# A one-step overflow loop, reordered last stores and identity products in TensorE's waits, in a hybrid decoder step

## The chip, the cores and the metric

One core of a Trainium2 chip runs the whole step as one program. The metric is the device time of one execution in microseconds. The engines are TensorE (PE; its weight loads are PEld), VectorE (DVE), ScalarE (ACT), GpSimd (POOL) and SyncE (SP); PEldq, ACTq, SPq and so on are their sequencers and queues in the rows.

## What is computed

One layer of a decoder, for 512 prompt tokens and 8 sample tokens, model width 1024, all in fp32:

```python
hp = modulate(xp, norm_mix_g[l], mp[0], mp[1])           # adaLN: RMSNorm * (1 + scale) + shift
q, k, v, qi, ki, wi, u, vg, ga, gb = project_inputs(hp, pos_p, w_in[l], ...)
attn_p = prompt_sparse_attention(q, k, v, qi, wi, ki)    # an indexer picks the keys of each query
gm_p = chunk_spatial_gating(u, vg, gm_spatial_w[l], gm_spatial_b[l])
xp = xp + mp[2] * merge_branches(attn_p, gm_p, ga, gb, w_proj_attn[l], w_proj_gmlp[l], w_out[l])
# the same for the samples, with paged caches of 2048 past keys
xp = xp + mp[5] * hierarchical_moe(modulate(xp, norm_ffn_g[l], mp[3], mp[4]), ...)
# top 1 of 4 groups, then top 2 of 8 SwiGLU experts in it: out += (silu(t @ wg) * (t @ wu) * gate) @ wd
```

The outputs are the two token sets and the new keys, values and indexer keys.

## The kernel before

The program is written out by hand for each engine, with semaphores between them. PSUM's eight banks are kept by the class `Banks`: `begin` makes TensorE wait until the former content of a bank is read, `filled` and `drained` mark a bank, `wait_full` and `wait_drained` wait for the marks. An engine's instructions run in the order in which they stand.

First stage: SP loads the constants (with the 128x128 identity `ident`), the tokens and the first weights of a stream. TensorE turns the five token tiles (`x_transposes_of`, L683; each waits for VectorE to have scaled its rows, `x_scaled`), forms the adaLN products (`ada_product`, L641; `ada_columns`, L656, waits for ScalarE's eviction), and begins the projection `A` in halves (`a_half`, L695; the first waits for VectorE's modulated columns, `h_ready`). Behind it come projection `B` (`rows_tile`, L731), the transposes of the indexer's queries and keys (L793, four tiles over two banks, so the third waits for ScalarE's eviction of the first), the indexer's products, the projections `C`, `D` and `U`, attention in eight groups, the gMLP branch and the merge.

Routing: for each token tile TensorE turns the rows (L1101), forms logits and places, and sums slots (`pick_sums`, `gate_sums`, L1134). From these come tables that say which rows each of 35 blocks of 64 rows takes. POOL gathers the rows of a block (L1613); the SP queue issues a part of the expert weights only when the first gather has landed (its wait on `x_got[0]`), and the rest as buffers come free.

Experts: 32 experts, 35 blocks (three experts have two). A block is `x_transposes` (4 transposes, L1247), `gate_up` (16 products, L1254), `hidden_transposes` (2, L1261) and `down` (4, L1268). The last block's rows do not go out through memory: TensorE adds them to the residual in PSUM, by `last_residual` (L1337, identity times residual) and `last_rows` (L1341). ScalarE evicts the sums, VectorE adds the rows that SP has read back (L2751, L2756, L2769) and SP stores the result (L1474, L1478); the samples go the same way (L1471, L1480).

Rows beyond the schedule would go into an overflow loop, `over_pairs`: TensorE, SP, POOL and ScalarE each load the number of steps from a tensor (L589) and run a loop (L590) of `N_OVER_STEPS` steps, each behind a condition (L591); a step holds the code of eight blocks written out. At its end each engine drains and meets the others at a barrier (L278).

Of the kernel before, what the change touches and what calls it, by code (L numbers as in the profile page):

```python
# [24 lines left out]
P = 128  # L25
# [64 lines left out]
OVER_AT_ONCE = 8  # L90
# [185 lines left out]
def decoder_step(nc, io):  # L276
    ctx = ExitStack()
    with ctx:  # L278
# [308 lines left out]
        def over_pairs(engine, pair):  # L587

            n_steps = engine.value_load(step_count[0:1, 0:1], min_val=0, max_val=N_OVER_STEPS)  # L589
            with engine.Fori(0, N_OVER_STEPS) as i:  # L590
                with engine.If(i < n_steps):  # L591
                    for q in range(OVER_AT_ONCE // 2):
                        pair(lambda per_pair, more: i * (per_pair * OVER_AT_ONCE // 2) + (per_pair * q + more))

# [22 lines left out]
        def _(pe):  # L617
# [81 lines left out]

            pe.wait_ge(const_in, 16)  # L700
            x_transposes_of(0)
# [4 lines left out]
            x_transposes_of(2)  # L706
            x_transposes_of(3)
# [4 lines left out]
            ada_product(2, 1)  # L712
            ada_columns(2)
            ring_wait(pe, "A")
# [73 lines left out]
            for t in range(NT):  # L788
                b = 4 + t % 2
                banks.begin(pe, ("qkiT", t), b)  # L790
                for j in range(3):
                    src = araw[:, t, j * P:(j + 1) * P] if j < 2 else ki_twice[:, t, :]
                    mm = pe.transpose(psum[:, b, j * P:(j + 1) * P], src, ident)  # L793
                banks.filled(mm, ("qkiT", t))
            pe.wait_ge(qi_dup_ready, 1)
# [367 lines left out]
            def step(f, i):  # L1163
# [27 lines left out]
                         "counts")  # L1191
            pick_sums(4)

# [80 lines left out]
            gate_sums(4)  # L1274
            for name in ("order", "tables", ("adaP", 10), ("adaP", 11), ("adaS", 10)):
                banks.wait_drained(pe, name)
# [42 lines left out]
            def pe_pair(at):  # L1319
                for j in range(2):  # L1320
                    lone_wait(pe, over_x[j], at(16, 16), over_passed)
                    x_transposes(j, j, over_xT)
                    pe.wait_ge(over_xT_out, at(2, j + 1))
                    pe.wait_ge(over_w[j], at(32, 32))
                    gate_up(j, w_gu[2 + j], over_gu)
                    lone_wait(pe, over_hidden, at(2, j + 1), over_passed)
                    hidden_transposes(j, over_hT)
                    pe.wait_ge(over_hT_out, at(2, j + 1))
                    down(j, w_dn[2 + j], over_y)
                lone_wait(pe, over_scaled, at(2, 2), over_passed)  # L1330
# [27 lines left out]
            last_residual(0, 1)  # L1358
            pe.wait_ge(dn_got[k], 16 * (LAST_POS // BUFFERS + 1))
# [14 lines left out]
            for h in range(2):  # L1374
                last_residual(NT - 1, h)
                banks.filled(last_rows(NT - 1, h), ("last", NT - 1, h))

            pe.wait_ge(over_ready, 1)
            for name in (("last", 0), ("last", 1), ("last", 2), ("last", NT - 1, 0), ("last", NT - 1, 1)):
                banks.wait_drained(pe, name)  # L1380
            over_pairs(pe, pe_pair)

        @block.sync
        def _(sp):
# [77 lines left out]
            over_pairs(sp, sp_pair)  # L1462
# [6 lines left out]
            sp.wait_ge(*s_scattered)  # L1469
            for c in range(2):  # L1470
                sp.dma_start(s_cols[:, 2 + c, :], sample_columns(by_token[c, SEQ:TOK, :])).then_inc(s_picked[0], 16)  # L1471
            for t in range(NT - 1):
                sp.wait_ge(y_ready, t + 1)
                sp.dma_start(io["y_p"][t * P:(t + 1) * P, :], picked[0][t]).then_inc(y_outs, 16)  # L1474
            for h in range(2):
# [8 lines left out]
        def _(pool):  # L1484
# [189 lines left out]
            over_pairs(pool, pool_pair)  # L1674
# [3 lines left out]
        def _(act):  # L1678
# [350 lines left out]
            over_pairs(act, act_pair)  # L2029
# [839 lines left out]
```

## Time and profile before

| | us |
|---|---|
| median of 3 runs | 792.92 |
| lowest, highest | 792.58, 798.65 |
| profiled execution | 794.43 |
| its span in the trace | 792.7 |
| TensorE busy (94% of the span) | 744.3 |
| VectorE busy | 407.6 |
| ScalarE busy | 210.9 |

Times in the rows are microseconds from the span's start. TensorE's rows are instructions: x16 means sixteen of them. The granted clock is TensorE's, as a share of 2.4 GHz. Busy time of an engine is an average over stages; what a stage is worth is read from the chain that ended last and from the waits at that place.

### The profile page before, as it was taken

To read this page: it belongs to the slowest core of one execution; us is meant where nothing else is said; L and a number is where in the kernel's file an instruction comes from. 1 tells how busy PE (TensorE), PEld (TensorE's weight loads), DVE (VectorE), ACT (ScalarE), POOL (GpSimd) and SP (SyncE) were. 2 spreads that over 40 slices of the span, in tenths; PEclk is the share of its full clock that TensorE was granted. 3 is DMA by queue.
4 is the path that set the end of the run, shared out by engine and by line. 5 is a ranking of instruction groups with operands and counts; after the bars stand their busy time and mean duration, and the time that the engine had idled before them with its cause. 6 is when DMAs were issued, how large, how long until landed. Compare 5 with 4: busy or idle time off the path is not lost.

```text
span 792.7 us, 11139 instructions
## 1 busy us (share of the span) xinstructions
PE 744.3 (94%) x4235; PEld 457.9 (58%) x4235; DVE 407.6 (51%) x940; ACT 210.9 (27%) x426; POOL 169.6 (21%) x193
## 2 busy tenths in 40 slices
PE   4999999999999989999999999987999999999886
PEld 3444465588766656887888344555555555555431
DVE  4124299998999989600214523883433232232225
ACT  4013243415366866103000211221111111111102
POOL 2030012051000000064400002454233333333210
PEclk9999999999999999999999999997999999999999
DMA  8962032533056444243132822148999999999987
GB/s 343 420 192 93 1 106 74 212 120 111 27 211 239 162 172 159 98 154 137 61 107 80 342 110 107 55 171 358 421 431 422 422 429 424 424 427 419 425 335 274
DMA packets 26832, 183.80 MB, mean 232 GB/s; under 512 B 6960, under 2 KB 7384, under 8 KB 15384
## 3 DMA queue, kind: packets, MB, share of 16 engines
q1 hardware_dynamic: 16328, 161.06, 50.2%
q0 software_dynamic: 9536, 19.72, 7.5%
q10 hardware_dynamic: 912, 2.26, 0.8%
q8 instruction: 36, 0.59, 0.3%
q14 instruction: 20, 0.16, 0.1%
HBM read 178.66 MB, written 14.44 MB: 244 GB/s over the span
## 4 chain that ended last, share of the span: by engine, by line
PE 79%; DMA 9%; ACT 4%; DVE 4%; issue 2%; POOL 1%; SPq 0%; DVEq 0%; POOLq 0%; ACTq 0%
PE psum L764 22%; PE psum L1254 13%; PE psum L731 11%; PE psum L1268 7%; DMA arena<-in_experts 5%; PE psum L695 3%; PE psum L641 3%; PE psum L1247 2%; DMA ring<-in_stream 2%; ACT arena L1687 2%; DMA arena<-in_cache_ki,stat 1%; PE psum L1155 1%; PE psum L949 1%; PE psum L624 1%; PE psum L960 1%
## 5 line engine op out<-in xcount | busy, mean ns | idle before, releaser
L764 PE MATMUL psum<-hT,ring 128*128 128x260 f32 x640 | 143.8, 384 | 0.9 <-issue 0.5
L1687 ACT ACTIVATE arena<-psum 128x512 f32<-128x512 f32 (+10 forms) x135 | 73.1, 576 | 236.0 <-PE psum L764 56.4
L764 PEld LDWEIGHTS psum<-hT,ring 128*128 128x128 f32 x640 | 120.5, 190 | 23.6 <-issue 4.4
L731 PE MATMUL psum<-ring,hT 128*128 128x512 f32 (+1 forms) x256 | 94.6, 523 | 0.0
L731 PEld LDWEIGHTS psum<-ring,hT 128*128 128x128 f32 x256 | 47.8, 192 | 43.7 <-issue 34.9
L1254 PE MATMUL psum<-ring,arena 128*64 128x256 f32 x608 | 70.7, 386 | 1.9 <-DMA ring<-in_experts 1.2
L1268 PE MATMUL psum<-arena 128*64 128x512 f32 x280 | 67.8, 605 | 1.4 <-issue 1.4
L1619 POOL DMA_INDIRECT expert_rows<-arena,router x34 | 34.5, 1014 | 142.0 <-DVE arena L2697 129.7
L1254 PEld LDWEIGHTS psum<-ring,arena 128*64 128x64 f32 x608 | 44.5, 140 | 32.2 <-issue 11.3
L2690 DVE COPY arena<-psum 128x128 f32<-128x128 f32 x35 | 10.2, 291 | 98.2 <-PE psum L1261 80.1
L1980 ACT ACTIVATE arena<-psum 64x256 f32<-64x256 f32 x35 | 13.4, 382 | 172.2 <-PE psum L1254 92.5
L764 PE MATMUL psum<-arena,ring 128*128 128x260 f32 x256 | 58.6, 391 | 0.0
L764 PEld LDWEIGHTS psum<-arena,ring 128*128 128x128 f32 x256 | 49.6, 194 | 7.9
L2697 DVE TENSOR_TENSOR arena<-psum,arena 128x512 f32<-128x512 f32 x35 | 24.2, 691 | 47.3 <-PE psum L1268 47.3
L1548 POOL DMA_INDIRECT arena<-in_cache_k,arena x16 | 15.4, 960 | 148.6 <-DVE arena L2331 141.2
L1254 PE MATMUL psum<-arena 128*64 128x256 f32 x352 | 40.0, 380 | 2.5 <-DMA arena<-in_experts 1.7
L1613 POOL DMA_INDIRECT arena<-t_rows,router x35 | 35.9, 1026 | 17.9 <-issue 10.1
L2194 DVE MAX8 arena<-arena 40x8 f32<-40x1025 f32 x32 | 38.7, 1211 | 0.7 <-issue 0.2
L2195 DVE FIND_INDEX8 arena<-arena 40x8 uint32<-40x1025 f32 x32 | 38.8, 1211 | 0.0
L2196 DVE MATCH_REPLACE8 arena<-arena 40x1025 f32<-40x1025 f32 x32 | 38.5, 1204 | 0.0
L1254 PEld LDWEIGHTS psum<-arena 128*64 128x64 f32 x352 | 25.5, 137 | 19.8 <-issue 5.6
L1268 PEld LDWEIGHTS psum<-arena 128*64 128x64 f32 x280 | 17.1, 136 | 27.7 <-issue 27.4
(395 smaller groups left out, 953.7 us busy)
## 6 DMA issues: line engine op xcount, KB each, us to landing
ring<-in_stream SPq DMA_DIRECT2D x21, 2048.0 KB, 8.3
ring<-in_experts SPq DMA_DIRECT2D x16, 2048.0 KB
arena<-in_experts SPq DMA_DIRECT2D x32, 1024.0 KB
arena<-in_experts SPq DMA_DIRECT2D x11, 2048.0 KB
hT<-in_experts SPq DMA_DIRECT2D x5, 2048.0 KB
ring<-expert_rows SPq DMA_DIRECT2D x8, 512.0 KB, 7.7
ring<-in_stream SPq DMA_DIRECT2D x2, 1280.0 KB, 6.0
arena<-in_x_prompt SPq DMA_DIRECT2D x4, 512.0 KB, 6.0
```

The costliest lines, as they stand in the source:

```text
L641: mm = pe.matmul(psum[32 * j:32 * j + 32, b, :], c_T[:, 4 * h + j, :], w[:, 4 * h + j, :], start=(h == 0), stop=(h == 1), tile_position=(0 ...
L731: mm = pe.matmul(psum[:, b, 0:width], hT[:, k, t * P:(t + 1) * P], w[:, k, :], start=(k == 0), stop=(k == KD - 1))
L764: mm = pe.matmul(psum[:, b0 + s, 0:HALF], w[:, k, f * P:(f + 1) * P], rhs[:, k, s * HALF:(s + 1) * HALF], start=(first and k == 0), stop=( ...
L1254: mm = pe.matmul(psum[SB * half:SB * half + SB, 2 + p, 0:DE], x_T[:, p, k, :], w[:, 4 * (k % 2) + k // 2, col:col + DE], start=(k == 0), s ...
L1268: mm = pe.matmul(psum[SB * half:SB * half + SB, 6 + p, :], hidden_T[:, p, f, :], w[:, f, 512 * half:512 * half + 512], start=(f == 0), sto ...
L1613: pool.indirect_dma_start(x_rows[:, b % X_BUFFERS, :], None, half_rows, bass.IndirectOffsetOnAxis(token_tab[:, label:label + 1], 0), bound ...
L1619: pool.indirect_dma_start(picks, bass.IndirectOffsetOnAxis(dest_tab[:, label:label + 1], 0), y_rows[:, b % 2, :], None, bounds_check=4 * T ...
L1687: ins = act.activation(out, in_, func, scale=scale)
L2194: lane.then(dve.max(best, s))
L2195: lane.mark(dve.max_index(idx_u[0:32 + NS, 8 * r:8 * r + 8], best, s))
L2196: lane.then(dve.match_replace(s, best, s, TAKEN))
L2697: dve.tensor_tensor(y_rows[:, p, :], psum[:, 6 + p, :], y_rows[:, p, :], ALU.mult).then_inc(done, 1)
```

## The change

The overflow loop has one step of sixteen blocks in place of two of eight. The number of steps is loaded by the caller; TensorE loads it ahead of the last block's `down`, and its waits for the last evictions move into the loop's body. The last tile's two residual products stand ahead of its two row products. SP's wait for the samples' scatter and the two loads behind it move behind the second prompt store. A new function `keep_busy` issues products of the identity with itself into a free bank; it is called at eight places.

```diff
-OVER_AT_ONCE = 8
+OVER_AT_ONCE = 16
 N_OVER_STEPS = N_OVER // OVER_AT_ONCE
...
-        def over_pairs(engine, pair):
-
-            n_steps = engine.value_load(step_count[0:1, 0:1], min_val=0, max_val=N_OVER_STEPS)
+        def over_steps(engine):
+
+            return engine.value_load(step_count[0:1, 0:1], min_val=0, max_val=N_OVER_STEPS)
+
+        def over_pairs(engine, pair, n_steps):
+
             with engine.Fori(0, N_OVER_STEPS) as i:
                 with engine.If(i < n_steps):
                     for q in range(OVER_AT_ONCE // 2):
...
+            def keep_busy(name, b, n):
+
+                banks.begin(pe, name, b)
+                for i in range(n):
+                    mm = pe.matmul(psum[:, b, 0:P], ident, ident, start=True, stop=True)
+                    if i == 0:
+                        banks.filled(mm, name)
+                banks.drained(mm, name)
+
             pe.wait_ge(const_in, 16)
+            keep_busy("idle0", 3, 10)
             x_transposes_of(0)
...
             x_transposes_of(2)
+            keep_busy("idle1", 3, 3)
             x_transposes_of(3)
             pe.wait_ge(c_silu, 1)
             ada_product(0, 0)
             x_transposes_of(4)
             ada_columns(0)
             ada_product(2, 1)
+            keep_busy("idle2", 0, 2)
             ada_columns(2)
+            keep_busy("idle3", 0, 4)
             ring_wait(pe, "A")
             a_half(0, 0)
...
                 banks.filled(mm, ("qkiT", t))
+                if t == 1:
+                    keep_busy("idle4", 2, 3)
...
                          "counts")
+            keep_busy("idle5", 4, 3)
             pick_sums(4)
+            keep_busy("idle6", 4, 2)
 
             banks.wait_drained(pe, "picks")
...
             gate_sums(3)
             gate_sums(4)
+            keep_busy("idle7", 6, 7)
             for name in ("order", "tables", ("adaP", 10), ("adaP", 11), ("adaS", 10)):
                 banks.wait_drained(pe, name)
             pe.wait_ge(x_got[0], 16)
...
             def pe_pair(at):
+                for name in (("last", 0), ("last", 1), ("last", 2), ("last", NT - 1, 0), ("last", NT - 1, 1)):
+                    banks.wait_drained(pe, name)
                 for j in range(2):
...
             last_residual(0, 1)
+            pe.wait_ge(over_ready, 1)
+            n_steps = over_steps(pe)
             pe.wait_ge(dn_got[k], 16 * (LAST_POS // BUFFERS + 1))
...
             for h in range(2):
                 last_residual(NT - 1, h)
+            for h in range(2):
                 banks.filled(last_rows(NT - 1, h), ("last", NT - 1, h))
 
-            pe.wait_ge(over_ready, 1)
-            for name in (("last", 0), ("last", 1), ("last", 2), ("last", NT - 1, 0), ("last", NT - 1, 1)):
-                banks.wait_drained(pe, name)
-            over_pairs(pe, pe_pair)
+            over_pairs(pe, pe_pair, n_steps)
...
-            over_pairs(sp, sp_pair)
+            over_pairs(sp, sp_pair, over_steps(sp))
...
-            sp.wait_ge(*s_scattered)
-            for c in range(2):
-                sp.dma_start(s_cols[:, 2 + c, :], sample_columns(by_token[c, SEQ:TOK, :])).then_inc(s_picked[0], 16)
             for t in range(NT - 1):
                 sp.wait_ge(y_ready, t + 1)
                 sp.dma_start(io["y_p"][t * P:(t + 1) * P, :], picked[0][t]).then_inc(y_outs, 16)
+                if t == 1:
+                    sp.wait_ge(*s_scattered)
+                    for c in range(2):
+                        sp.dma_start(s_cols[:, 2 + c, :], sample_columns(by_token[c, SEQ:TOK, :])).then_inc(s_picked[0], 16)
...
-            over_pairs(pool, pool_pair)
+            over_pairs(pool, pool_pair, over_steps(pool))
...
-            over_pairs(act, act_pair)
+            over_pairs(act, act_pair, over_steps(act))
```

## Rows read from the trace of the kernel before

**Rows 1.** The page: the chain by engine, and a DMA issue's size and landing.
```profile
PE 79%; DMA 9%; ACT 4%; DVE 4%; issue 2%; POOL 1%; SPq 0%; DVEq 0%; POOLq 0%; ACTq 0%
...
arena<-expert_rows SPq DMA_DIRECT2D x2, 32.0 KB, 1.8
```

**Rows 2.** The chain that ended last, in order of time: start, length, what.
```profile
49.12 6.33 PE psum L695 x16
...
76.83 8.40 PE psum L731 x16
...
86.72 7.07 PE psum L731 x16
...
538.11 3.58 DMA arena<-t_rows,router
...
727.63 37.94 DMA arena<-in_experts
...
771.67 1.87 PE psum L1268 x8
...
777.76 1.91 PE psum L1337 x4
779.68 1.06 PE psum L1341 x4
...
783.90 1.07 PE psum L1341 x2
```

**Rows 3.** Stretches: length, busy by engine (instructions), granted clock, DMA share, GB/s.
```profile
28.00:30.00 2.00, 2.00 (x4) 0.96 (x4) 0.60 (x2) 0.00 (x0) 0.00 (x0) 0.57 1.04 442
...
74.00:76.00 2.00, 1.69 (x17) 1.36 (x17) 0.00 (x0) 1.48 (x7) 0.00 (x0) 1.00 0.00 0
76.00:78.00 2.00, 2.00 (x8) 0.84 (x5) 0.00 (x0) 1.02 (x1) 0.00 (x0) 0.52 0.00 0
...
535.00:540.00 5.00, 2.95 (x18) 1.98 (x17) 2.90 (x15) 0.37 (x1) 2.54 (x4) 0.69 0.92 387
```

**Rows 4.** Timeline: start, length, engine, line, what; in brackets idle before, releaser.
```profile
16.04 1.97 PE L683 MATMUL psum<-const,arena 128*128 128x128 f32 x8 [0.20 <-DVE arena L2069]
...
25.21 1.06 PE L656 MATMUL psum<-const,arena 128*128 128x9 f32 x8 [0.72 <-ACT arena L1687]
...
27.38 8.00 PE L695 MATMUL psum<-ring,hT 128*128 128x452 f32 x16 [1.11 <-DVE hT L2084]
...
73.32 0.99 PE L793 MATMUL psum<-const,arena 128*128 128x128 f32 x6 [0.97 <-ACT arena L1687]
...
525.51 1.09 PE L1101 MATMUL psum<-const,arena 128*128 128x128 f32 x8 [0.66 <-DVE arena L2418]
...
785.62 0.69 DVE L2769 TENSOR_TENSOR ring<-ring,arena 128x512 f32<-128x512 f32 x1 [0.62 <-ACT arena L1687]
...
787.00 0.36 SPq L1480 DMA_DIRECT2D out_y_s<-arena  x1
```

**Rows 5.** Sequencer rows of lines: durations in ns (min/median/max), first and last start.
```profile
L265 PEldq EVENT_SEMAPHORE  x3: 51/51/51, 781.8 to 785.6; - x3
...
L1361 PEldq EVENT_SEMAPHORE  x1: 717/717/717, 770.3 to 770.3; - x1
...
L589 PEldq TENSOR_LOAD <-router x1: 1080/1080/1080, 785.7 to 785.7; - x1
...
L591 ACTq COMPARE_BRANCH  x2: 50/52/55, 786.2 to 787.1; - x2
L591 PEldq COMPARE_BRANCH  x2: 232/2076/3920, 787.4 to 791.9; - x2
...
L278 ACTq DRAIN  x1: 8/8/8, 787.5 to 787.5; - x1
...
L278 SPq DRAIN  x1: 13/13/13, 790.1 to 790.1; - x1
L278 PEldq DRAIN  x1: 8/8/8, 792.4 to 792.4; - x1
```

## The prediction, made before the changed kernel ran

> **What bounds the kernel now.** I read the chain of work that ended last first, then the granted clock by short windows, then the timeline at the places that the diff touches, and last the sequencers' own rows at the end. The chain by engine is TensorE for 79% and DMA for 9% [rows 1]: up to the experts nearly every step is a TensorE product or what one released. Two things break this. At 538.11 the chain goes into the gather of the first block's rows, which lands 3.58 us later; the SP queue issues the next part of the expert stream only behind it (its wait on `x_got[0]`). From there the weights are the bound: the chain has a DMA of 37.94 us up to 765.57 [rows 2]. So microseconds that TensorE saves ahead of 538 move that gather, the stream and the end with them; what it saves between there and 765 is waited away at 765.57; behind that they count again.
>
> Within the first part TensorE's clock costs time. The granted clock is 1.00 (2.4 GHz) nearly everywhere, but 0.57 in 28 to 30 and 0.52 in 76 to 78, parts of stretches at the lower level (1.2 GHz). Ahead of the first the engine had waited 0.72 and 1.11 us for other engines, with products of 9 columns between; ahead of the second it was busy 1.69 of 2.00, with transposes and products of few columns [rows 3, 4]. The price stands in equal work: sixteen rows of L695 take 8.00 us at 27.38 and 6.33 at 49.12; sixteen of L731 take 8.40 at 76.83 and 7.07 at 86.72 [rows 2, 4]. That is 1.67 and 1.33 us. The very first transposes were slow too: eight of L683 take 1.97 us at 16.04, eight of the same shape in L1101 take 1.09 at 525.51 [rows 4]; their duration is that of the lower level.
>
> The end is a barrier that TensorE reaches last: SP drains at 790.1, TensorE at 792.4 [rows 5].
>
> **The overflow loop.** `step_count` is zero for these inputs: the 35 blocks of the schedule are all that run. One step in place of two changes no arithmetic; it changes jumps. TensorE's sequencer waits until 785.6 for the last evictions (the last of three L265 rows), loads the count (1.08 us from 785.7), and its two L591 branches over the skipped body take 3.92 and 0.23 us. ScalarE's two take about 0.05 each [rows 5]. After the change the waits stand inside the skipped body and the count is loaded earlier, so the sequencer runs into the branch as soon as it has issued the last products. How far ahead of execution it is, one row shows: the first L265 wait ends at 781.8, when products that run to 784.97 were already issued [rows 2, 5]. Even if the branch starts only there and takes the same 3.92, TensorE is through at about 786.3, under the cover of SP. Without this cover (branch behind the last product) it would be 785 + 3.9 + 0.4 = 789.3, at SP's new end. **Gain 792.4 - 790.1 = 2.3**, and SP ends the kernel.
>
> The moved load is not free. It now stands on the sequencer ahead of the last `down`, with that product, the last evictions, VectorE's sums and the stores behind it: 1.08 plus register steps, 1.5 in all (785.7 to the branch at 787.4, less the loop's two moves). It starts at about 770.4, where the sequencer's wait L1361 for the evicted hidden rows begins now, and `down` begins at 771.67, behind the residual in flight [rows 2, 5]. Lower bound 0; if the load first waits for that residual to end, 1.5. I take 770.4 + 1.5 + 0.1 - 771.67 = **0.3 lost**, since ScalarE's and POOL's loads need no idle engine.
>
> **The reordered end.** Residual and row products of the last tile alternate now, at 1.05 to 1.07 us a pair, four pairs. Grouped, four residual rows take 1.91 (777.76) and four row products 1.06 (779.68) [rows 2]: 2.97 against 4.23, the last product 1.26 earlier. About half is not worth having: both halves are now ready at once, and ScalarE evicts them one after the other. VectorE's last addition, at 785.62, would come 0.7 earlier, with the 0.3 above **0.4**, and with it the sample's store at 787.00 [rows 4]. The first two prompt stores no longer stand behind the sample's loads, whose wait is for the last scatter, so less is in flight when the sample's store goes out. It lands at about 789.9 now, 2.9 us after its issue; loads of its size land in 1.8 [rows 1]. Between gain 0 and 1.1 I take **0.5**. What the stores are moved past on SP is that wait and two small loads; VectorE needs these only behind its last addition, so they are covered. The end: 2.3 + 0.4 + 0.5 = **3.2 gained**, bounds 2.0 (the load costs 1.5) and 3.8.
>
> **The identity products.** The trace has no `ident` by `ident` product. An fp32 product shows as two rows (eight products of `a_half` are the sixteen of L695), a transpose as one; at 128 columns a row takes 1.09/8 = 0.136 us at the upper level, 1.97/8 = 0.246 at the lower [rows 4]. One product is thus 0.27 or 0.49.
> - `idle0`, ten: 4.9 us at the lower level, behind the constants, SP's first transfer, and ahead of transposes that wait for VectorE: hidden, at worst some tenths late.
> - `idle1`, three, is not hidden: only 0.20 us was idle ahead of the transposes at 16.04 [rows 4]. Six rows are 1.48 at the lower level, 1.28 late. What it delays ends at the upper level, which the next products have: I take half, **0.65 lost**. Best case: `idle0` raises the clock for all four tiles. Then ScalarE gets its first halves 0.44 earlier twice and the last tile is 0.88 shorter: 1.7 gained.
> - `idle2`, two, 0.54, in the wait of 0.72 at 25.21; `idle3`, four, 1.09, in the wait of 1.11 at 27.38; `idle4`, three, 0.82, in the wait of 0.97 at 73.32 [rows 4]. All fit, with little over; at the lower level each would be late by its own length less that wait, up to 0.9 for `idle3`. Their worth: if the clock holds at 28 and at 76, **1.67 and 1.33 gained**. I take both in full; lower bound none.
> - `idle5` to `idle7`, twelve, in the routing stage, where TensorE is busy 2.95 of 5.00 us at a granted 0.69 [rows 3]. The tables wait for the bank of `idle6` directly ahead of them: **0.1 lost** (0 to 0.3). `idle7` is at most 14 x 0.246 = 3.4 us, in front of the gather's landing; what it is late beyond that, the stream covers.
>
> **Sum.** 1.67 + 1.33 + 3.2 - 0.65 - 0.1 = 5.45, say 5.5. The profiled execution took 794.43 (span 792.7 and 1.7 around it): 788.9. The median of the runs shown is 792.92, 1.5 below it; the same gain from there gives **787.4**.
>
> **Rivals.**
> 1. The products do not hold the clock, at one place or at both: the engine was busy 1.69 of 2.00 ahead of 76 and the clock fell all the same, so being busy is not enough. Against it: these add 128 columns a row, where the falls came behind products of few. Gain 5.5 less 1.33 to 3.0: 788.7 to 790.4.
> 2. The clock is up from the first tile on: 0.65 becomes a gain of 1.7, 785.0. Against it: between `idle0` and the third tile TensorE is idle more than half the time.
> 3. ScalarE's jump stalls as TensorE's did, since the skipped body doubles. ScalarE drains at 787.5; with 3.87 more, less the saved second step and the earlier eviction, at about 790.4, where SP would at 789.2: 1.2 back, 788.6. For it speaks the 3.92 row; against it that four pairs' body costs ScalarE 0.05 [rows 5], and its eight are nearer to that than to TensorE's four.
> The Trainium skill has a rule for this (Runtime: NRT & Kernel Launch, Instruction fetch mechanics): a sequencer prefetches in sequence, and a taken branch to a target outside the pages it holds waits for a DMA. TensorE's 3.92 agrees with it; by that rule a body grown past what ScalarE holds stalls as well, and the time is that of this rival.
> 4. The other side: slower. The same sum of waits and products, shifted, lets the clock fall where it held: in the routing stage and between the attention groups TensorE works in short pieces between other engines' steps. Each fall costs 1.33 to 1.67 as the rows show; from four new ones on the gain is gone, and five give about 794.5.
>
> **How the numbers follow.** The forecast (both falls gone, end shorter, gain 4.5 to 6.5) gets 0.45; rival 1 0.27; rival 2, or something between it and the forecast, 0.12; rival 3 0.10; rival 4 0.06. The forecast's own range is 786.4 to 788.4. The range 784.8 to 791.0 takes in rivals 1 to 3 and the end's lower bound, and leaves out the best of 2 and all of 4. Within 1% (about what a measurement of this kernel can tell from no change) is 785.0 to 800.8: faster 0.07, same 0.92, slower 0.01.
>
> **What would show it.** Right: L695 at 27 in about 6.4 for sixteen and L731 at 76 in 7.1, granted 1.00 there; TensorE's drain ahead of SP's; the last four residual rows in one piece of 1.9; a span near 787. Wrong: the fourth tile's transposes ending before 18 (rival 2) or after 19; a ScalarE branch of microseconds; the last `down` more than 0.5 behind its residual; low stretches at new places.

## The result and the profile after

The changed kernel takes 791.0 us in the median of 20 executions (787.62 to 794.0), the kernel before 794.12 (790.28 to 798.65): ratio 0.996, 95% interval 0.9944 to 0.9977, 3.2 us. Forecast were 5.5 us and a median of 787.4. That median counts from 792.92, the median of three executions; the twenty of the kernel before have 794.12, so 1.2 of the 3.6 between 787.4 and 791.0 is the base and not the change. Compared twice more beside other kernels it had 0.9927 (0.9906 to 0.9948) and 0.9947 (0.9927 to 0.9968); the three together lie near 4 us. The profiled execution below took 794.0 us (span 792.2), the slowest of the 20; the table of the experiments has two other executions.

The chain of work that ended last, behind the last weights, answers to the end of [rows 2]; columns are start, duration, what.

```profile
766.67 3.67 PE psum L1274 x32
...
771.67 1.06 PE psum L1360 x2
772.73 1.89 PE psum L1288 x8
...
776.17 6.36 DMA expert_rows<-arena,router
...
782.92 4.70 DMA arena<-expert_rows
...
787.71 0.24 DVE arena L2798
```

The last weights are there 1.05 later than before (766.67 for 765.62). `down` follows its residual at once (772.73 is 771.67 + 1.06): the moved load costs nothing. Then the chain leaves TensorE: it goes through GpSimd's last scatter and the sample's two loads. The one that VectorE waits for takes 4.70, and the median of the two is 3.8 where it was 1.8 [rows 1]. The chain does not count a drain as work; what ended last shows in the sequencers' rows.

The sequencers' rows at the end answer to [rows 5]: L594 is the branch over the skipped body, L593 the loop around it, L278 the drain and the barrier, L589 the load of the count.

```profile
L589 PEldq TENSOR_LOAD <-router x1: 484/484/484, 771.4 to 771.4; - x1
...
L594 POOLq COMPARE_BRANCH  x1: 58/58/58, 776.9 to 776.9; - x1
L594 PEldq COMPARE_BRANCH  x1: 6464/6464/6464, 778.9 to 778.9; - x1
L594 ACTq COMPARE_BRANCH  x1: 50/50/50, 785.8 to 785.8; - x1
...
L593 POOLq ALU_OP  x1: 53/53/53, 782.3 to 782.3; - x1
...
L278 POOLq EVENT_SEMAPHORE  x2: 17/17/17, 792.0 to 792.1; - x2
...
L278 POOLq DRAIN  x1: 9303/9303/9303, 782.6 to 782.6; - x1
L278 PEldq DRAIN  x1: 8/8/8, 785.6 to 785.6; - x1
...
L278 SPq DRAIN  x1: 13/13/13, 790.4 to 790.4; - x1
```

TensorE is no longer last: its branch begins at 778.9, while products are still in flight, takes 6.46 us and is through at 785.4. SP drains at 790.4. But the barrier opens at 792.1, because GpSimd comes at 791.9: its branch at 776.9 takes 58 ns, its next instruction comes at 782.3, 5.4 us later, and its drain then takes 9.30. The same rows of the kernel before, which do not stand in [rows 5]:

```profile
L590 POOLq ALU_OP  x2: 32/42/53, 776.4 to 777.1; - x2
...
L591 POOLq COMPARE_BRANCH  x2: 50/54/58, 775.9 to 776.9; - x2
...
L278 POOLq DRAIN  x1: 9303/9303/9303, 777.4 to 777.4; - x1
```

There the instructions behind GpSimd's two branches came 0.5 and 0.2 us later, and the same drain of 9.30 ended at 786.7, hidden below SP's 790.1 and TensorE's 792.4.

The short windows answer to [rows 3]; the column that matters is PEclk, the third number from the end of a line (0.50, 1.00, 1.00).

```profile
28.00:30.00 2.00, 2.00 (x8) 1.58 (x8) 1.58 (x4) 0.00 (x0) 0.00 (x0) 0.50 0.98 418
76.00:78.00 2.00, 1.69 (x17) 1.40 (x16) 0.00 (x0) 1.34 (x7) 0.00 (x0) 1.00 0.00 0
...
535.00:540.00 5.00, 4.44 (x36) 3.61 (x35) 3.66 (x21) 0.70 (x2) 2.37 (x6) 1.00 0.92 316
```

At 76 and at 535 the clock is up where it was down before. In the first stage it is down at 28 in this execution, in spite of the products. TensorE's timeline there:

```profile
14.99 0.83 PE L707 MATMUL psum<-const 128*128 128x128 f32 x6
16.23 1.09 PE L686 MATMUL psum<-const,arena 128*128 128x128 f32 x8 [0.41 <-DVE arena L2093]
...
24.52 1.23 PE L707 MATMUL psum<-const 128*128 128x128 f32 x4
25.53 1.72 PE L659 MATMUL psum<-const,arena 128*128 128x9 f32 x8
27.10 2.05 PE L707 MATMUL psum<-const 128*128 128x128 f32 x8
28.95 8.30 PE L698 MATMUL psum<-ring,hT 128*128 128x452 f32 x16
```

`idle1` (six rows, 0.83) ends before the fourth tile is ready, so it delays nothing. `idle2` and `idle3` run at the lower level (eight rows in 2.05 instead of 1.14) and push the first half of A from 27.38 to 29. In another execution of the same kernel, changed_again, the same rows read:

```profile
24.11 1.06 PE L659 MATMUL psum<-const,arena 128*128 128x9 f32 x8
25.02 1.14 PE L707 MATMUL psum<-const 128*128 128x128 f32 x8
26.46 6.33 PE L698 MATMUL psum<-ring,hT 128*128 128x452 f32 x16 [0.30 <-DMA ring<-in_stream]
```

Here the sixteen rows of A take 6.33 instead of 8.00 [rows 4], the 1.67 forecast, and begin 0.9 earlier. That 0.9 is not shown to be the products': VectorE begins the columns that release A (L2084, 26.69 in the kernel before) between 26.65 and 28.91 in the four kernels without any product, and between 25.58 and 27.67 in the eleven traces with all of them.

### The profile page after: what moved, and what is told of

It reads as the page before. It is cut to its first block, busy times and chain, and to the rows that moved or that the text cites. A ratio compares the mean times of both kernels' runs of the same rounds, so it can differ in the third digit from the quotient of the medians.

```text
span 792.2 us, 11251 instructions
## 1 busy us (share of the span) xinstructions
PE 752.2 (95%) x4303; PEld 468.4 (59%) x4303; DVE 407.5 (51%) x940; ACT 210.8 (27%) x426; POOL 170.3 (21%) x193
## 4 chain that ended last, share of the span: by engine, by line
PE 77%; DMA 11%; ACT 4%; DVE 4%; issue 2%; POOL 1%; SPq 0%; POOLq 0%; DVEq 0%; ACTq 0%
PE psum L780 22%; PE psum L1274 13%; PE psum L747 10%; PE psum L1288 7%; DMA arena<-in_experts 5%; PE psum L698 3%; PE psum L644 3%; PE psum L1267 2%; DMA ring<-in_stream 2%; ACT arena L1711 2%; DMA arena<-in_cache_ki,stat 1%; PE psum L1173 1%; PE psum L967 1%; PE psum L627 1%; PE psum L978 1%
## 5 line engine op out<-in xcount | busy, mean ns | idle before, releaser
L1274 PEld LDWEIGHTS psum<-arena 128*64 128x64 f32 x352 | 25.5, 137 | 20.1 <-issue 5.6
L2366 DVE TENSOR_TENSOR arena<-arena,psum 128x520 f32<-128x520 f32 x16 | 11.1, 696 | 43.2 <-PE psum L780 43.2
## 6 DMA issues: line engine op xcount, KB each, us to landing
hT<-in_experts SPq DMA_DIRECT2D x5, 2048.0 KB, 23.9
```

The costliest lines, as they stand in the source:

```text
L1274: mm = pe.matmul(psum[SB * half:SB * half + SB, 2 + p, 0:DE], x_T[:, p, k, :], w[:, 4 * (k % 2) + k // 2, col:col + DE], start=(k == 0), s ...
```

## The experiments

Two times place a gain in each execution: when the first gather lands (it starts the expert stream, whose last weights come 223.3 to 224.7 us later in all of these kernels), and how far behind the last weights the barrier opens. "Clock" is the granted clock in 28 to 30 and in 76 to 78. All from the one profiled execution of each; the ratio is of all its timed ones to the kernel before on the same chip.

| kernel | ratio (95%) | clock | gather lands | barrier behind last weights, last engine |
|---|---|---|---|---|
| before | 1 | 0.57, 0.52 | 541.7 | 27.0 TensorE |
| changed | 0.9960 (0.9944 to 0.9977) | 0.50, 1.00 | 542.8 | 25.4 GpSimd |
| changed_again | 0.9927 (0.9906 to 0.9948) | 1.00, 1.00 | 539.6 | 25.4 GpSimd |
| changed_third | 0.9947 (0.9927 to 0.9968) | 1.00, 1.00 | 541.1 | 25.7 GpSimd |
| two_steps | 0.9916 (0.9899 to 0.9933) | 1.00, 1.00 | 536.9 | 23.8 SP |
| sp_order | 0.9956 (0.9938 to 0.9974) | 1.00, 1.00 | 536.6 | 26.0 SP |
| two_steps_sp_order | 0.9933 (0.9906 to 0.9959) | 1.00, 1.00 | 537.9 | 25.7 SP |
| short_body | 0.9913 (0.9891 to 0.9935) | 1.00, 1.00 | 537.2 | 23.4 SP |
| short_body_again | 0.9933 (0.9908 to 0.9959) | 0.50, 1.00 | 540.7 | 23.4 SP |
| short_body_load_mid | 0.9916 (0.9891 to 0.9941) | 1.00, 1.00 | 540.1 | 23.9 SP |
| tail_alone | 0.9969 (0.9953 to 0.9986) | 0.61, 0.56 | 544.8 | 24.1 SP |
| no_products | 0.9991 (0.9971 to 1.0010) | 0.50, 0.50 | 544.1 | 25.3 GpSimd |
| no_idle01 | 0.9976 (0.9961 to 0.9992) | 1.00, 1.00 | 538.0 | 25.6 GpSimd |
| no_idle01_again | 0.9951 (0.9934 to 0.9967) | 1.00, 1.00 | 538.1 | 25.5 GpSimd |
| no_idle23 | 0.9989 (0.9973 to 1.0004) | 0.50, 1.00 | 541.5 | 25.4 GpSimd |
| no_idle4 | 0.9940 (0.9920 to 0.9961) | 1.00, 1.00 | 537.6 | 25.4 GpSimd |
| no_routing | 0.9979 (0.9961 to 0.9997) | 1.00, 1.00 | 542.9 | 25.5 GpSimd |
| products_alone | 1.0041 (1.0017 to 1.0065) | 1.00, 1.00 | 537.5 | 33.6 TensorE |
| products_short_body | 0.9964 (0.9939 to 0.9988) | 1.00, 1.00 | 537.4 | 26.3 SP |
| short_body_alone | 0.9995 (0.9975 to 1.0015) | 0.90, 0.85 | 542.2 | 24.8 SP |

The same kernel moves by up to 0.0033 from one comparison to the next (changed, no_idle01): 2.6 us. Terms of 1 us are read from the traces, not from the ratios.

### The end

Theory: GpSimd's jump and drain end last. Rival: SP's last store, held up by the late loads.

**Two steps again.**

```diff
-OVER_AT_ONCE = 16
+OVER_AT_ONCE = 8
```

> The changed kernel with two overflow steps of eight blocks again; the rest stays. Theory, GpSimd's jump: in the changed kernel GpSimd's next instruction behind its branch over sixteen blocks comes 5.4 us late (776.9 to 782.3), and its drain of 9.30 us from 782.6 is what the barrier at 792.1 waits for. With the shorter body its drain begins about 11.5 us behind the last weights instead of 15.9, ends near 21, and the end goes over to SP, which drained 23.7 behind the last weights: the barrier comes 24.0 behind them instead of 25.4, so about 1.4 us faster than the changed kernel, 0.994 of the kernel before. TensorE's jump costs 3.9 and 0.23 again, covered. Rival, the late loads: SP's last store, held up by the sample's two loads, sets the end, and nothing changes (25.4, 0.996).

```profile
L278 POOLq DRAIN  x1: 9303/9303/9303, 772.8 to 772.8; - x1
...
L278 SPq DRAIN  x1: 13/13/13, 784.6 to 784.6; - x1
```

The last weights were there at 760.97, so GpSimd's drain begins 11.8 behind them (changed kernel 15.9) and ends at 21.1; TensorE's first jump takes 6.04 us and not the 3.9 expected, under SP's cover; SP is last, and the barrier comes 23.8 behind, 1.6 us earlier than in the changed kernel. The theory holds.

**SP's order of before**, with one step and with two.

```diff
             for t in range(NT):
                 for c in (1, 0):
                     sp.dma_start(picked[c][t], ...)
+            sp.wait_ge(*s_scattered)
+            for c in range(2):
+                sp.dma_start(s_cols[:, 2 + c, :], ...)
             for t in range(NT - 1):
...
-                if t == 1:
-                    sp.wait_ge(*s_scattered)
-                    for c in range(2):
-                        sp.dma_start(s_cols[:, 2 + c, :], ...)
```

> The changed kernel with SP's wait for the scatter and the two loads of the sample's rows back ahead of the prompt stores. Theory, GpSimd's jump: the loads land about 1.8 us behind their issue again instead of 5.1, VectorE's last three additions follow its last prompt addition at once, SP drains about 1.2 us earlier, and the end does not move, since GpSimd's drain still ends last, 25.4 us behind the last weights: 0.996 of the kernel before. Rival, the late loads: the end comes about 1.2 us earlier, 24.2 behind the last weights, 0.9945.

> The changed kernel with both taken back: two overflow steps, and SP's loads of the sample's rows ahead of the prompt stores. What stays of the changed end is the early load of the step count and the grouped residual products. Theory, GpSimd's jump first and the late loads behind it: the end comes 22.6 to 23.2 us behind the last weights (before 27.0, changed kernel 25.4), 2.2 to 2.8 us faster than the changed kernel, 0.993 of the kernel before. Rival, late loads alone: the same end as with SP's order alone, 24.2.

Both theories miss here. The loads go first again, but SP gets later, not earlier: 25.8 and 25.6 behind the last weights instead of 23.7. The three prompt stores now wait for the scatter and go out in one piece with all that follows, and the sample's store is followed by SP's drain 4 us behind its issue (782.04 to 786.0):

```profile
776.24 1.00 SPq L1494 DMA_DIRECT2D arena<-expert_rows  x2
777.29 1.78 SPq L1497 DMA_DIRECT2D out_y_p<-ring  x3
779.79 2.21 SPq L1501 DMA_DIRECT2D out_y_p<-ring  x2
782.04 0.67 SPq L1503 DMA_DIRECT2D out_y_s<-arena  x1
```

So the late loads are a cost inside a step that pays: with two steps the new order on SP is worth 1.9 us (25.7 to 23.8), with GpSimd's stall only 0.6. Not all of it is the order's: in the kernel before SP drained 24.5 behind the last weights with the same order, and why the last store landed sooner there is open.

**A short body**: one step whose eight pairs run as a loop around one written-out pair; then also the sample's loads behind the first prompt store.

```diff
-                    for q in range(OVER_AT_ONCE // 2):
-                        pair(lambda per_pair, more: i * (per_pair * OVER_AT_ONCE // 2) + (per_pair * q + more))
+                    with engine.Fori(0, OVER_AT_ONCE // 2) as q:
+                        pair(lambda per_pair, more: q * per_pair + more)
...
-                if t == 1:
+                if t == 0:
```

> The changed kernel whose one overflow step runs its eight pairs of blocks as a loop around one written-out pair, so that the skipped body is an eighth as long. Theory, the jump is slow where its target is far: GpSimd's next instruction comes within 0.6 us of its branch (changed kernel 5.4), its drain begins 11 us behind the last weights; TensorE's branch takes under 1 us (6.5 in the changed kernel), covered either way; the end comes 23.6 to 24.0 behind the last weights, SP last, as with two steps: 0.992 of the kernel before. Rival, the jump costs the same at any length, or the inner loop adds its own: GpSimd's drain ends last again, 25.4.

> As with the short body, and SP's wait for the scatter with the two loads of the sample's rows directly behind the first prompt store, not the second. Theory: the loads then have no prompt store right ahead of them on the queue and land within 2.5 us of their issue (4.7 in the changed kernel), VectorE's additions for the sample follow its last prompt addition at once, and the end comes 23.0 to 23.6 behind the last weights, 0.4 us faster than the short body alone. Rival: what the second prompt store loses by waiting for the scatter piles the stores up at the end, as with the order of the kernel before (25.7), and it is 1 to 2 us slower than the short body alone.

The branch and its next instruction in the kernel with the short body alone changed:

```profile
L594 POOLq COMPARE_BRANCH  x1: 50/50/50, 771.3 to 771.3; - x1
L594 PEldq COMPARE_BRANCH  x1: 364/364/364, 773.2 to 773.2; - x1
...
L593 POOLq ALU_OP  x1: 53/53/53, 771.8 to 771.8; - x1
```

TensorE's branch takes 0.36 us instead of 6.46, GpSimd's next instruction comes 0.5 behind its branch instead of 5.4, and the barrier comes 23.4 behind the last weights, 2.0 before the changed kernel's. That is the price of the long jump. Moving the loads one store further up gave nothing (23.9).

What a long jump waits for can be seen in the packets of the two instruction queues, q8 and q14 in the profile's list of DMA queues. In the changed kernel a packet of 8 KB on q14 starts at 780.72, 1.6 us ahead of GpSimd's late instruction, and one of 16 KB on q8 at 782.98, 2.4 us ahead of the end of TensorE's jump. It is the same in every trace: all ten stalls of GpSimd (5.2 to 5.5 us) end 1.6 to 1.8 us behind such a packet's start, all sixteen long jumps of TensorE (3.8 to 6.7 us) 2.4 to 2.5 us behind. In the jumps that take under 0.6 us to the next instruction there is none, but for one that starts at the very end of TensorE's second jump in the kernel before. So the waits end with a transfer of code.

**The changed end alone**: two steps, all eight groups of products left out.

> Only the changed end, without GpSimd's long jump: no identity products, two overflow steps of eight blocks, and the early load of the step count, the grouped residual products and the new order on SP. Theory: the end comes 23.6 to 24.0 us behind the last weights (kernel before 27.0), SP last, GpSimd's drain over at 21: 3.2 us faster than the kernel before, 0.996. The first stage runs as in the kernel before, with the clock at 0.5 at the start of A and behind the transposes of queries and keys. Rival, the end was never worth that and the products bring everything: within 1 us of the kernel before, 0.999.

The end is 24.1 instead of 27.0 and the ratio 0.9969, 2.5 us (1.1 to 3.7). That is 2.9 us in the trace and, with the products, 3.2 in two_steps: the forecast's 3.2 for the end holds where GpSimd does not stall.

### The products

**Groups left out** of the changed kernel: all eight; the first and second; the third and fourth; the fifth; the last three. Each edit is of this kind, and the changed kernel ran beside three of them:

```diff
-            keep_busy("idle2", 0, 2)
             ada_columns(2)
-            keep_busy("idle3", 0, 4)
```

> The changed kernel without any of the eight groups of identity products. Theory, the products give little: the clock falls inside the first stage with them too, and what they win at the transposes of queries and keys (1.3 us) is about what they cost in the first stage, so the time is within 1 us of the changed kernel, 0.995 to 0.997 of the kernel before. Rival, the prediction's terms: both falls come back and the time is 2.2 us above the changed kernel's, 0.9985. In this run's profile the sixteen rows of the first half of A begin at 27.4 and the sixteen rows of B that follow the transposes take 8.4 us instead of 7.1, if the clock falls there as it did in the kernel before.

Slower than the changed kernel in each of its three comparisons, by 2.5 us at the least: the rival, the prediction's terms, comes nearer. Both falls are back (0.50, 0.50).

> The changed kernel once more, unaltered, beside the kernels that leave out some of its products. Theory: its first profiled execution was one in which the clock fell in the first stage in spite of the products (granted 0.50 in 28 to 30, the first half of A from 28.95); in the three others with the same products it did not (1.00 there), and VectorE's work at 88 stood 3.2 to 4.3 us earlier than in the kernel before. So this look shows 1.00 in 28 to 30 and in 76 to 78, sixteen rows of the first half of A in about 6.4 and sixteen of B in 7.1, with 3 chances in 4; GpSimd's drain of 9.30 us ends last again, 25.4 behind the last weights; 0.995 of the kernel before. Rival, the products don't hold the clock in the first stage: 0.50 there again.

> The changed kernel without the first two groups of products (ten ahead of the first token tile, three ahead of the fourth). Theory: these two only shift where the clock rises among the token tiles, and the third and fourth group hold it from 24 on; the first half of A begins within 0.5 us of 27.4, at 1.00, and the time is within 0.7 us of the changed kernel. Rival, the first groups are needed as well: the clock is 0.50 in 28 to 30 and the time 1.5 us or more above the changed kernel.

> The changed kernel without the third and fourth group of products (two and four, in the waits at 24.5 and 26.2). Theory: these two hold the clock at the start of A; without them it falls there as in the kernel before, sixteen rows of the first half of A take 8.0 us instead of 6.4, and the time is 1.6 us above the changed kernel, 0.998 of the kernel before. Rival, the first two groups hold it alone: 1.00 in 28 to 30 and no change.

> The changed kernel without the three products among the transposes of queries and keys. Theory: the clock falls at 76 as in the kernel before (granted about 0.5 in the two microseconds behind the transposes), sixteen rows of B there take 8.1 to 8.5 us instead of 7.1, and the time is 1.65 us above the changed kernel (VectorE's lead grew by 1.65 between 73 and 88 in each of four looks with these products). Rival, the other groups or the shifted phase keep the clock up there: 7.1, no change.

> The changed kernel without the last three groups of products (three, two and seven in the routing stage). Theory: these lie beside waits or ahead of a transfer; without them the first gather lands 0.1 to 0.3 us earlier, the clock falls at about 536 for 3 to 14 us as in the kernel before, the first experts' products at the lower clock (5.4 instead of 3.7 us for a block's first sixteen) wait for nothing that the weights do not set, and the time is within 0.5 us of the changed kernel. Rival, the lower clock delays the tables ahead of the gather or the first buffers that come free: 1 us or more slower.

The windows at 28 and 76 of the kernel without `idle2` and `idle3`, then of the one without `idle4`:

```profile
28.00:30.00 2.00, 2.00 (x4) 0.74 (x4) 0.37 (x1) 0.00 (x0) 0.00 (x0) 0.50 0.98 418
76.00:78.00 2.00, 2.00 (x8) 0.87 (x5) 0.51 (x2) 1.02 (x1) 0.00 (x0) 1.00 0.03 8
```

```profile
28.00:30.00 2.00, 2.00 (x6) 1.05 (x7) 1.10 (x3) 0.00 (x0) 0.00 (x0) 1.00 0.96 410
76.00:78.00 2.00, 2.00 (x6) 0.82 (x5) 1.40 (x4) 0.39 (x1) 0.00 (x0) 1.00 0.00 0
```

All twenty traces have the same VectorE instructions in the same order, so the time between the starts of two of them shows in which stretch a kernel is faster. The first column names the two by their starts in the kernel before; times in us.

| stretch | before | `idle2`, `idle3` in, clock 1.00 at 28 (13 traces) | in, 0.50 at 28 (2) | no_idle23 | no_products, tail_alone |
|---|---|---|---|---|---|
| 26.69 to 65.76 | 39.08 | 37.38 to 37.60 | 39.96, 40.03 | 39.08 | 39.08, 39.07 |
| 65.76 to 89.43 | 23.67 | 22.01 to 22.05 | 22.01, 22.02 | 22.01 | 23.66, 23.66 |
| 284.76 to 327.75 | 43.00 | 42.98 to 44.63 | 42.99, 44.64 | 43.00 | 44.32, 44.44 |
| 327.75 to 377.82 | 50.06 | 48.82 to 48.84 | 48.83, 48.83 | 48.83 | 48.83, 48.84 |
| 392.66 to 409.00 | 16.34 | 14.65 to 17.99 | 17.98, 14.65 | 17.98 | 17.99, 17.99 |
| 524.04 to 536.94 | 12.90 | 13.15 to 13.17, no_routing 12.89 | 13.16, 13.17 | 13.16 | 13.74, 12.89 |

`idle2` and `idle3` carry the first row: 1.7 us, gone in no_idle23, and turned into a loss of 0.9 in the two executions in which the clock fell all the same. The second row is worth 1.66 in every kernel that has some of the products, the one without `idle4` (22.01) too, and 0 to 0.14 in the four that have none. So the products hold the clock at 76, but that `idle4` does it is not shown. The last row costs 0.26. Together the products bring 3.1 us at the gather where the clock holds at 28.

The other rows are not theirs. The clock also falls near 296 and 398 in kernels with and without products: in the third row 1.3 to 1.6 us are lost in the six executions with a granted clock of 0.88 in 290 to 304, one of them no_products; in the fifth the time is 14.65, 16.34 or about 17.98 where the clock in 388 to 410 is 1.00, 0.92 or 0.84. In the fourth row the profiled execution of the kernel before is 1.2 behind all others, short_body_alone too, which is the same program up to the overflow loop. These falls, the start of A and the gather's own transfer (2.8 to 4.6 us) are why the gather differs by several us between executions of one kernel, and why the mean over the fifteen with `idle2` and `idle3` (539.0) against the five without (542.9) is no measure of the products.

Without `idle0` and `idle1` the trace shows the same fourth tile (it begins at 15.89 in changed_again and in no_idle01) and the same start of A; the time was 3.9 us worse in one comparison and level in the other (no_idle01_again beside changed_third), so no effect of theirs is shown. Without the last three groups the kernel was slower than expected, 0.9979. Its trace does not lay that on them: the routing stretch is 0.26 shorter than with them, the lower clock in 535 to 540 (0.71) notwithstanding, and the gather is late mainly because the clock fell near 296 and longer near 398, 3.2 us more than in the kernel before. Why the mean of its twelve executions is low stays open.

### Does the sum hold?

**The products alone**, put into the kernel before (the function and its eight calls, nothing else); and the changed kernel, the short body and the one without the first groups once more.

> The kernel before with the eight groups of identity products and nothing else: two overflow steps, its waits, its step count and its SP order. Theory: the products bring 3 to 4.5 us by themselves (first gather near 538.7 where the kernels without them have 541.7 to 544.8, last weights 223.9 behind it), and the end stays at 27.0 behind the last weights with TensorE's drain last: 0.9945 to 0.996 of the kernel before. Rival, the prediction's terms: 2.25 us, 0.997. Rival, the sum of both parts is all that the changed kernel's first timing showed: 1.5 us, 0.998.

> The changed kernel unaltered, once more, beside the short body. Its first timing gave 0.996, the second 0.9927. Theory: products (3 to 4.5 us) and end (1.6 us) add up to 4.6 to 6 us, 0.9925 to 0.994, and the first timing lay at the slow edge because executions with a fall of the clock in the first stage were many in it. Rival: the first timing holds, 0.996 or more, and the second was the exception.

> The kernel with the short body once more, beside the changed kernel on one chip. Theory, GpSimd's jump: 1.6 to 2.0 us faster than the changed kernel in the same comparison, since the end comes 23.4 to 23.8 behind the last weights instead of 25.4; 0.9905 to 0.992 of the kernel before. Rival, the gain seen lay in the chance of the clock's falls: the same time as the changed kernel.

> The changed kernel without the first two groups of products, once more. The first time it took 0.9976 in the mean of twelve runs while its profiled execution, the fastest of them, showed all that the products are to hold: 1.00 in 28 to 30 and 76 to 78. Theory: without these groups the clock rises later among the token tiles in most executions, and the lower level then reaches into the first half of A; about 0.997, and this look, if it is a typical one, shows 0.50 within 18 to 30. Rival: the first two groups do nothing and it is level with the changed kernel beside it.

The products alone made the kernel slower, by 3.3 us. Not ahead of the last weights: its gather lands at 537.5, 4.2 earlier than before (about 3.1 from the products, 1.2 from the fourth row above). The loss is on TensorE's two jumps:

```profile
L591 PEldq COMPARE_BRANCH  x2: 3832/5268/6705, 783.7 to 788.3; - x2
```

In the kernel before they take 3.92 and 0.23 [rows 5]; with 34 products (68 rows) more ahead of them 3.83 and 6.71, though the body is the same. The barrier comes 33.6 behind the last weights. The jumps are 6.4 us longer, against 3.1 gained: about the 3.3 that were timed. In two_steps, with the early load, both jumps lie under SP's cover. changed_third, 0.9947, lies between its theory and its rival.

The short body was faster than the changed kernel beside it (0.9933 to 0.9947), with intervals that overlap; in its trace the end is 2.3 shorter, but the clock fell in its first stage. The theory on the first two groups falls: 1.00 throughout, level with the changed kernel.

**The short body in the kernel before**, with and without the products (its edit as above, `OVER_AT_ONCE = 16`).

> The kernel before with the eight groups of identity products, and its overflow loop as one step of a loop around one written-out pair; the order of waits, residuals and SP's stores as before. Theory: the products alone were slower (1.0041) only because TensorE's two jumps behind its last waits cost 3.8 and 6.7 us there, where the kernel before paid 3.9 and 0.2; with a body an eighth as long the jump takes under 0.5 us, TensorE drains near 22.5 behind the last weights, SP at 24.5 sets the end at 24.7 (products alone 33.5, kernel before 27.0), and the time is 0.991 to 0.9935. Rival: the products cost their time somewhere ahead of the last weights, and it stays above 0.998.

> The kernel before with the short body alone: one step, a loop around one written-out pair, and nothing else. Theory: TensorE's two jumps (4.15 us, behind its wait for the last evictions) go, SP sets the end at 24.7 behind the last weights instead of 27.0, 2.3 us faster, 0.997; no clock is held, mean granted clock 0.982 as in the kernel before. Rival: the early load of the step count and the new orders are what shortens the end, and the short body by itself gives under 1 us, 0.999.

With the short body the products gain again: 0.9964 instead of 1.0041, TensorE's drain 22.4 behind the last weights instead of 33.4. So the jumps were the cause. The time expected, 0.991 to 0.9935, was missed, in part because SP, expected at 24.5, is last at 26.2 with its old order; 4.6 of this pass from the sample's store to SP's drain, 3.2 in short_body_alone. The short body alone shortens the end from 27.0 to 24.8 as expected; its ratio, 0.9995, doesn't show it, within the 2 to 3 us that comparisons differ by.

## Why the prediction was wrong

The sum, 5.5 us, had 2.25 for the products and 3.2 for the end. The traces show 3.1 and 1.6, 4.7 together where the clock holds at 28; the three comparisons gave 3.2, 5.8 and 4.2. So the products' part was mis-sized to the low side and the end's to the high side, and that the sum is not further off is luck. Why the first comparison gave least isn't settled.

- **The step that failed: "TensorE is through at about 786.3, under the cover of SP", "and SP ends the kernel."** Its first half is right: the branch began ahead of the last products, as [rows 5] let one expect, and drained at 785.6. But the doubled body also stands in front of GpSimd. Its jump, 0.5 us before, became 5.4, and its drain of 9.30 us behind it ended last. The price is 1.6 (two_steps) to 2.0 (short_body): the end gained 1.6 instead of 3.2. Rival 3 had this mechanism on ScalarE, where it does not happen (50 ns, next instruction 0.5 later). It was weighed for one engine and not for every engine that jumps; the row that was needed is GpSimd's drain at 777.4, which left only 3.4 us of room to SP's.
- **"So they are covered", of the sample's loads**, missed: the later one landed 4.70 behind its issue and VectorE waited 0.98 for it. Its last addition ended 0.4 later behind the last weights (21.8 for 21.4) and not 0.4 earlier. SP's drain came out right all the same, 24.5 to 23.7 behind the last weights, 0.8 for 0.4 + 0.5, but by luck: the sample's store landed in 1.8 instead of 2.9, 1.1 for 0.5. The moved load cost 0 for 0.3.
- **The clock at A, 1.67, "I take both in full"**: that is what it is worth where it holds (6.33 for sixteen rows, 1.7 in the stretch), but it does not always: in two of fifteen executions it fell. In the profiled execution of the changed kernel it fell, the first half of A came 1.6 later than before, and this is the execution in which rival 1 was right for this place.
- **The clock behind the transposes**: 1.33 forecast; sixteen rows of B take 7.06 instead of 8.40 in the chain (1.34), and eight of L833 take 1.13 where L815 took 1.45, 0.32 more that was not counted, 1.66 in all. That the products hold it is shown, that `idle4` does is not.
- **`idle1`, 0.65 lost**: nothing where the third tile ran at the upper level, as in the profiled execution: VectorE is what the fourth tile waits for, 0.41 at 16.23 even behind these products. Where the third ran at the lower one, as in two_steps (1.97, then the six rows in 1.49), the fourth follows without a wait, and from the third's start to the fourth's end it takes 4.66 instead of 4.13, 0.5 lost. That the first tiles of the kernel before ran at the lower level is read from their durations alone; its granted clock reads 1.00 in 12 to 20.
- **`idle5` to `idle7`, 0.1 lost**: 0.26, within the bounds given.
- **Rival 2**, the clock up from the first tile on, came about in one of the thirteen profiled executions with all of `idle0` to `idle3`, but gained nothing at A: in no_idle4 all four tiles take 1.09, and then TensorE waits 0.58 and 0.62 for weights and A begins at 27.88. In the profiled execution the first tile still takes 1.97.
- **Rival 4**, the clock falling at new places and the kernel slower, did not come about: the falls near 296 and 398 are those of kernels without products too, and the mean granted clock over the timed executions is 0.989 to 0.991 in the changed kernel's three comparisons and 0.982 in the kernel before.

## What to carry to other kernels

Before a skipped body grows, list for each engine that jumps over it what still stands behind the jump, drains included, and how much room that has to the end; a body that is never run is better a loop around a short text than written out. Identity products in a wait can hold TensorE's clock, but they are code too: here they moved a later jump and cost 6.4 us there until that jump was taken out of the way. With a clock that falls at other places from one execution to the next, one profile can show the opposite of the mean; compare several, and stretch by stretch: the landing of the gather mixed what the products did with falls that came without them.

## What was not expected of the hardware

- A jump's price is not in the branch instruction alone. GpSimd's branch took 58 ns, the gap behind it 5.4 us. TensorE's waits are inside the branch: 0.36 us over one pair, 5.6 to 6.6 over eight, and over four 3.8 to 6.7, or 0.23 in the second jump of the four other kernels with two steps.
- The Trainium skill (Runtime: NRT & Kernel Launch, Instruction fetch mechanics) says that fetching ahead is sequential and that a taken branch to a target outside the pages held waits for a DMA. The traces agree with it: GpSimd's eight pairs stall it and its four do not, TensorE's second jump costs 0.23 or 6.71 with the same body and other code ahead of it, and each long wait ends 1.6 to 2.5 us behind the start of a packet on an instruction queue.
- GpSimd's closing drain takes 9.30 us in the changed kernel and in the kernel before, whether it begins 11.8 or 15.9 us behind the last weights; in three of the kernels with the short body it took 9.79 to 9.94.
- Small loads on SP's queue behind two prompt stores land in 3.8 us (median of the two; 4.70 the one waited for) instead of 1.8.
